# Four RMS norms of a decoder trunk, moved from phases of their own into the phases that multiply their result

**Trace summary.** The page is one execution under the profiler, slowest core; times in us unless marked ns, Lnnn a source line. Parts: engine busy times, 40 slices in busy tenths (PEclk is TensorE's granted clock), DMA queues, the critical chain, the costliest instruction groups (busy, mean ns, idle before and its releaser), DMA issues. The chain is left out here.

```text
span 4678.8 us, 77496 instructions
## 1 busy us (share of the span) xinstructions
PE 3892.4 (83%) x29645; PEld 3336.8 (71%) x29645; DVE 2356.6 (50%) x3054; ACT 1174.4 (25%) x1872; POOL 399.8 (9%) x739
## 2 busy tenths in 40 slices
PE   6887885776777869999896999789898087999899
PEld 5786333444444659999896889677777087999899
DVE  2488888888887224443312444444443524434411
ACT  3223662222222222222202222322221012222300
POOL 0011102333333100000000000000000000000000
PEclk8998997888888789999998999877777598999999
DMA  2465316988887321111222222210100231111122
GB/s 93 153 208 165 112 48 214 311 290 294 288 289 245 113 100 46 46 45 45 65 81 92 74 83 83 81 33 19 37 19 15 78 138 50 45 45 46 44 82 64
DMA packets 212105, 512.41 MB, mean 110 GB/s; under 512 B 34153, under 2 KB 67321, under 8 KB 205298
## 3 DMA queue, kind: packets, MB, share of 16 engines
q1 hardware_dynamic: 148306, 305.03, 19.9%
q0 software_dynamic: 62640, 203.84, 12.5%
q10 hardware_dynamic: 912, 0.28, 0.0%
HBM read 454.87 MB, written 54.56 MB: 109 GB/s over the span
## 5 line engine op out<-in xcount | busy, mean ns | idle before, releaser
L263 PE MATMUL ps<-ffn_hh,up_wh 128*128 128x344 f32 x2112 | 678.6, 321 | 59.8 <-DVE up_wl L255 59.8
L265 PE MATMUL ps<-ffn_hl,up_wh 128*128 128x344 f32 x2112 | 677.0, 321 | 0.0
L264 PE MATMUL ps<-ffn_hh,up_wl 128*128 128x344 f32 x2112 | 676.3, 320 | 0.0
L263 PEld LDWEIGHTS ps<-ffn_hh,up_wh 128*128 128x128 f32 x2112 | 398.8, 189 | 60.9 <-issue 60.9
L265 PEld LDWEIGHTS ps<-ffn_hl,up_wh 128*128 128x128 f32 x2112 | 398.8, 189 | 0.0
L264 PEld LDWEIGHTS ps<-ffn_hh,up_wl 128*128 128x128 f32 x2112 | 398.7, 189 | 0.0
L458 PE MATMUL ps<-down_ah,down_wh 128*128 128x344 f32 x1056 | 342.5, 324 | 31.3 <-DVE down_al L492 18.7
L459 PE MATMUL ps<-down_ah,down_wl 128*128 128x344 f32 x1056 | 339.5, 321 | 0.0
L460 PE MATMUL ps<-down_al,down_wh 128*128 128x344 f32 x1056 | 339.4, 321 | 0.0
L1106 DVE TENSOR_TENSOR pg_prod<-pg_k,pg_q 128x1024 f32<-128x1024 f32 x256 | 313.4, 1224 | 34.6 <-DVE rw_mxt L2141 4.6
L1068 POOL DMA_DIRECT2D pg_v<-in_v_pages x512 | 275.3, 538 | 557.1 <-issue 487.1
(11 more groups left out here) (457 smaller groups left out, 7300.6 us busy)
## 6 DMA issues: line engine op xcount, KB each, us to landing
pg_k<-in_k_pages SPq DMA_DIRECT2D x512, 256.0 KB, 4.5
pg_v<-in_v_pages POOLq DMA_DIRECT2D x512, 256.0 KB, 4.6
up_w<-in_w_ff SPq DMA_DIRECT2D x44, 1034.0 KB, 4.8
odd_w<-in_w_odd SPq DMA_DIRECT2D x33, 526.0 KB, 4.0
scratch_odd_rows<-odd_cv POOLq DMA_DIRECT2D x32, 516.0 KB, 4.4
down_w<-in_w_down SPq DMA_DIRECT2D x32, 448.0 KB, 3.3
dn_x<-scratch_odd_rows SPq DMA_DIRECT2D x8, 1536.0 KB, 7.8
scratch_x<-out_x POOLq DMA_DIRECT2D x16, 516.0 KB, 2.9
```

Source lines behind the costliest of these rows:

```text
L263: pe.matmul(out, wh, xh, start=(k == 0), stop=False)
L264: pe.matmul(out, wl, xh, start=False, stop=False)
L265: mm = pe.matmul(out, wh, xl, start=False, stop=(k == n - 1))
```

**Timings so far.**

| | before |
|---|---|
| median of three runs | 4680.5 us (4674.18 to 4684.39) |
| profiled execution | 4680.36 us, span 4678.8 us |
| TensorE matmul busy | 3892.4 us (83%) |
| VectorE busy | 2356.6 us (50%) |
| ScalarE busy | 1174.4 us (25%) |
| mean granted TensorE clock | 0.892 of full speed |

**Task.**

```python
def rmsnorm(x, g):
    return x * lax.rsqrt(jnp.mean(x * x, axis=-1, keepdims=True) + RMS_EPS) * g

h = rmsnorm(x, norm_mix_even); y = mix_even(h, ...)   # first product: h @ w_in_even
x = x + y
h = rmsnorm(x, norm_ffn[0]);   x = x + conv_ffn(h)    # (silu(conv(h @ w_gate)) * (h @ w_up)) @ w_down
h = rmsnorm(x, norm_mix_odd);  y = mix_odd(h, ...)    # first product: h @ w_in_odd, then a causal conv of width 4
x = x + y
h = rmsnorm(x, norm_ffn[1]);   x = x + conv_ffn(h)
```

**Modification.** The norm phases are gone. A class `Norm` puts their parts into the phases that multiply the result (`qk_phase`, `ffn_up_phase` of both layers, `odd_phase`). Where an earlier phase made x, that phase squares each tile that it has added up (ScalarE) and adds the squares of all eight tiles into one tile `T.acc` (VectorE); the norm then needs one sum over `T.acc`. Only the first norm, over the input, keeps its squares. The first two weight tiles are rounded and split ahead of x and are multiplied row tile by row tile, as each is split. In the odd phase the taps of all tiles are loaded once into a buffer of their own, weight buffers are loaded again as soon as they are split, and a weight tile is rounded and split in the iteration two tiles ahead; qk rounds two tiles ahead likewise. In the down phase x has one buffer in place of two. The matmuls stay the same in number, but for the sums.

The class, and how the first tiles are multiplied:

```diff
+    def sums_pe(self, pe, bank):
+        ps, ones = self.T.ps, self.T.const("ones")
+        if self.sq is None:
+            for c in range(GRP):
+                mm = pe.matmul(ps[:, bank + c, 0:GC], ones, self.T.acc[:, c * GC:(c + 1) * GC], start=True, stop=True)
+            mm.then_inc(self.summed, 1)
+            return
...
+    def products_pe(self, pe, tiles):
+
+        T = self.T
+        for k in range(KT):
+            pe.wait_ge(self.split, k + 1)
+            wk = slice(k * P, (k + 1) * P)
+            for bank, hi, lo, done in tiles:
...
+                    g, out = slice(c * GC, (c + 1) * GC), T.ps[:, bank + c, 0:GC]
+                    pe.matmul(out, hi[:, wk], T.hh[:, k, g], start=(k == 0), stop=False)
+                    pe.matmul(out, lo[:, wk], T.hh[:, k, g], start=False, stop=False)
+                    mm = pe.matmul(out, hi[:, wk], T.hl[:, k, g], start=False, stop=(k == KT - 1))
+                    if k == KT - 1:
+                        mm.then_inc(done, 1)
```

The residual phase (ScalarE, VectorE):

```diff
+            def squares(i, j):
+                for c in range(GRP):
+                    act.wait_ge(added, 6 * i + 3 * j + c + 7)
+                    act.wait_ge(gathered, 6 * i + 3 * j + c + 1)
+                    act.activation(sq[:, (j + c) % 2, :], x[:, j, c * GC:(c + 1) * GC], ACT.Square).then_inc(squared, 1)
+
...
+            def gather(i, j):
+                for c in range(GRP):
+                    dve.wait_ge(squared, 6 * i + 3 * j + c + 1)
+                    part = T.acc[:, c * GC:(c + 1) * GC]
+                    dve.tensor_tensor(part, part, sq[:, (j + c) % 2, :], ALU.add).then_inc(gathered, 1)
+
...
+            with dve.Fori(1, LAST) as i:
                 rest(2 * i + 1, 1)
+                gather(i - 1, 1)
                 add(i, 0)
                 rest(2 * i + 2, 0)
+                gather(i, 0)
                 add(i, 1)
```

The down phase (VectorE, GpSimd):

```diff
             with dve.Fori(0, LAST) as i:
                 add(i, 0)
                 rest(i, 1, 1)
+                gather(i, 0)
                 rest(i, 1, 2)
                 rest(i + 1, 0, 0)
...
+            pool.sem_inc(x_free, 1)
+            if squares_too:
+                pool.memset(T.acc[:, :], 0.0).then_inc(zeroed, 1)
```

The up phase (SyncE), then the odd phase (SyncE, TensorE, ScalarE, VectorE):

```diff
+    norm = Norm(T, sems, f"norm_ffn{l}", x_dram, a[:, FT - KT:FT, :], a[:, FT - KT - 1, :])
...
+            sp.dma_start(w[:, 0, :], w_dram[0]).then_inc(w_in[0], 16)
+            norm.load_sp(sp)
+            sp.dma_start(w[:, 1, :], w_dram[1]).then_inc(w_in[1], 16)
+            with sp.Fori(1, FT // 2) as i:
```

```diff
         def _(sp):
-            with sp.Fori(0, NT // 2) as i:
+            sp.dma_start(w[:, 0, :], io["w_odd"][0, :, 0:PAR]).then_inc(w_in[0], 16)
+            norm.load_sp(sp)
+            sp.dma_start(w[:, 1, :], io["w_odd"][1, :, 0:PAR]).then_inc(w_in[1], 16)
+            sp.dma_start(taps[:, :, :], io["w_odd"][0:NT, :, PAR:PAR + 4 + 3 * NS].rearrange("t p n -> p t n"))\
...
                 for j in range(2):
-                    sp.wait_ge(silu_done, 2 * i + j + 1)
-                    sp.dma_start(w[:, j, :], io["w_odd"][bass.ds(2 * i + j, 1), :, :].rearrange("a p n -> (a p) n"))\
+                    sp.wait_ge(w_split, 2 * i + j - 1)
+                    sp.dma_start(w[:, j, :], io["w_odd"][bass.ds(2 * i + j, 1), :, 0:PAR].rearrange("a p n -> (a p) n"))\
...
+            norm.sums_pe(pe, 0)
+            pe.wait_ge(w_split, 2)
+            norm.products_pe(pe, [(3 * j, wh[:, j, :], wl[:, j, :], product) for j in range(2)])
+            with pe.Fori(1, NT // 2) as i:
+                tile(i, 0)
+                tile(i, 1)
...
+                    act.activation(row[:, j, 3 + c * GC:3 + (c + 1) * GC], ps[:, 3 * j + c, 0:GC], ACT.Copy)\
+                       .then_inc(row_in, 1)
+                if not last:
+                    weights(i + 1, j)
+                act.wait_ge(conv_done, 2 * i + j + 1)
+                act.activation(cv[:, j, :], cv[:, j, :], ACT.Silu).then_inc(silu_done, 1)
...
+                if not last:
+                    rest(2 * i + j + 2, j)
 
             rest(0, 0)
-            with dve.Fori(0, NT // 2) as i:
+            rest(1, 1)
+            norm.split_dve(dve)
+            dve.wait_ge(taps_in, 16)
```

More of the change, by code:

```diff
@@ L9 @@
-from contextlib import ExitStack
+from contextlib import ExitStack, contextmanager
 import concourse.bass as bass
@@ L182, in load_phase @@
     sems.clear()
[L185 to L200, removed]
-            for k in range(KT):
[L202 to L211, removed]
-                if k >= 2:
[L213 to L227, removed]
-                for c in range(GRP):
[L229 to L245, removed]
@@ new lines, with __init__, load_sp, root_act @@
+class Norm:
+    def __init__(self, T, sems, gain, x_dram, x, rinv, sq=None):
+        self.T, self.x_dram, self.x, self.rinv, self.sq, self.g = T, x_dram, x, rinv, sq, T.vec(gain)
+        self.x_in = [sems(f"norm_x_in{k}") for k in range(KT)]
+        self.squared, self.summed, self.logged, self.rooted, self.sq_used, self.scaled, self.rounded, self.split = (
+            sems("norm_" + n) for n in ("squared", "summed", "logged", "rooted", "sq_used", "scaled", "rounded", "split"))
+    def load_sp(self, sp):
+        for k in range(KT):
+            sp.dma_start(self.x[:, k, :], self.x_dram[k]).then_inc(self.x_in[k], 16)
+    def sums_pe(self, pe, bank):
[5 more added lines that the diff above has]
+            return
+        for k in range(KT):
+            pe.wait_ge(self.squared, k + 1)
+            for c in range(GRP):
+                mm = pe.matmul(ps[:, bank + c, 0:GC], ones, self.sq[:, k % 2, c * GC:(c + 1) * GC], start=(k == 0),
+                               stop=(k == KT - 1))
+            mm.then_inc(self.sq_used, 1)
+        pe.wait_ge(self.sq_used, KT)
+        pe.sem_inc(self.summed, 1)
+    def root_act(self, act, bank):
+        act.preload_act_table_set(EXP_LN_SET)
+        if self.sq is not None:
+            for k in range(KT):
+                act.wait_ge(self.x_in[k], 16)
+                if k >= 2:
+                    act.wait_ge(self.sq_used, k - 1)
+                act.activation(self.sq[:, k % 2, :], self.x[:, k, :], ACT.Square).then_inc(self.squared, 1)
+        act.wait_ge(self.summed, 1)
+        act.activation(self.rinv.rearrange("p (c n) -> p c n", c=GRP), self.T.ps[:, bank:bank + GRP, 0:GC], ACT.Ln,
+                       scale=1.0 / D_MODEL, bias=self.T.vec("eps_rms")).then_inc(self.logged, 1)
+        act.wait_ge(self.logged, 1)
+        act.activation(self.rinv, self.rinv, ACT.Exp, scale=-0.5).then_inc(self.rooted, 1)
+    def round_act(self, act):
+        for k in range(KT):
+            act.wait_ge(self.scaled, k + 1)
+            act.activation(self.T.hh[:, k, :], self.x[:, k, :], ACT.Copy).then_inc(self.rounded, 1)
+    def split_dve(self, dve):
+        dve.wait_ge(self.rooted, 1)
+        for k in range(KT + 1):
+            if k < KT:
+                dve.wait_ge(self.x_in[k], 16)
+                dve.scalar_tensor_tensor(out=self.x[:, k, :], in0=self.x[:, k, :], scalar=self.g[:, k:k + 1],
+                                         in1=self.rinv, op0=ALU.mult, op1=ALU.mult).then_inc(self.scaled, 1)
+            if k >= 1:
+                dve.wait_ge(self.rounded, k)
+                dve.tensor_tensor(self.T.hl[:, k - 1, :], self.x[:, k - 1, :], self.T.hh[:, k - 1, :].bitcast(F32),
+                                  ALU.subtract).then_inc(self.split, 1)
+    def products_pe(self, pe, tiles):
+        T = self.T
+        for k in range(KT):
+            pe.wait_ge(self.split, k + 1)
+            wk = slice(k * P, (k + 1) * P)
+            for bank, hi, lo, done in tiles:
+                for c in range(GRP):
+                    g, out = slice(c * GC, (c + 1) * GC), T.ps[:, bank + c, 0:GC]
[4 more added lines that the diff above has]
+                        mm.then_inc(done, 1)
@@ L283, in residual_phase @@
     x_in = [sems("x_in0"), sems("x_in1")]
-    (product, added, stored, x_free, w_rounded, w_split, src_rounded, src_split) = (
-        sems(n) for n in ("product", "added", "stored", "x_free", "w_rounded", "w_split", "src_rounded", "src_split"))
+    (product, added, stored, x_free, w_rounded, w_split, src_rounded, src_split, zeroed, squared, gathered) = (
+        sems(n) for n in ("product", "added", "stored", "x_free", "w_rounded", "w_split", "src_rounded", "src_split",
+                          "zeroed", "squared", "gathered"))
     with ExitStack() as ctx:
@@ L317, in _ @@
                 weights(i, 0)
+                squares(i - 1, 0)
                 weights(i, 1)
+                squares(i - 1, 1)
+            squares(LAST, 0)
+            squares(LAST, 1)
         @block.tensor
@@ L394, in down_phase @@
     NP, LAST = len(PARTS), KT // 2 - 1
-    w_in, x_in = [sems(f"w_in{v}") for v in range(NP)], [sems("x_in0"), sems("x_in1")]
-    (w_rounded, w_split, w_used, a_rounded, a_split, product, added, stored, x_free) = (
+    w_in, x_in = [sems(f"w_in{v}") for v in range(NP)], sems("x_in")
```

(179 more changed lines are left out.)

86 lines of the change are left out of this document (46 added, 40 removed).

**Forecast.** TensorE was taken as the bound where the change acts, standing still during norms. Savings of 99 (three later norms), 18 (first norm) and 45 (odd phase), less 3 for gathering, gave 159: from 4680.5 to 4521 us, range 4480 to 4570.

**Effect.** Change in run time: -2.9%.

The kernel took 4543.4 us, the median of four runs (4540.95 to 4544.44), where the kernel before took 4682.1 beside it: ratio 0.9706, interval 0.9689 to 0.9723, 138.6 us less. Forecast were 4521 us, from 4480 to 4570.

The account below looks back on a forecast made before the run.

Parts of the forecast that it names:

- The norms ahead of the up phases: Up phases of both layers: 40 us saved per norm, 33 net after late next weights; three later norms together 99.
- Two steps: Up-phase norms: products of two weight tiles done about 32 us in; next weights then come 6 to 8 us late.
- The norm ahead of the odd phase: Odd phase: third of the later norms, forecast to save 33 us net, like those ahead of the up phases.
- two weight tiles rounded and split, so the split starts about 9 us in: Three later norms: after sums of a gathered tile, Ln and Exp, x's split starts about 9 us in.
- The first norm: Norm ahead of the qk phase: keeps its squares, hides only loading and products, saving 18 us.
- late weights: Three later norms: first two weight tiles end together, so the next weights come 6 to 8 us late.
- The pauses between odd tiles: Odd phase: weights loaded and split a tile ahead remove TensorE's waits between tiles, 36 us; 45 us taken as saved.
- What gathering costs: Phases that make x: about 3 us per tile in ScalarE's and VectorE's idle time; 3 us lost in all.
- the way to lose: Squares and gathers ahead of weights hold TensorE about 7 us in each of 24 tiles: 168 us, 4690; slower 0.02.

**Why the prediction was right, and where its sum missed.**

**The main cause.** Before the change TensorE did none of its products for 49 to 51 us from the request of x to the first product, at each of four norms (it was busy for 16 of them, with the sums of squares), and it paused for some microseconds between the odd phase's weight tiles. The measured 139 us are cut out of that time, in three ways. With the squares of the later three norms taken in the phases that use them, and not where x is made, the kernel took 4588.0 us, 50 more than the changed kernel by their ratios to the kernel before. With the first two weight tiles multiplied only after the whole split it took 4586.1, 45 more by the same reckoning; about 11 of these are not the overlap but sums in the qk phase that then stand behind a whole tile's products, so some 34 are left (an estimate). The kernel before, with only the odd phase's weights and taps handled the new way, took 4627.3, 49 less. The three add up to about 133, near the 139, each known to some 11 us; no one of them is the gain. What the barriers that fell and the weights asked for ahead of x give by themselves was in no run: little is left for them.

**The norms ahead of the up phases: right, to a few us.** Forecast were 33 us each, and the stretches that hold them won 34.8 and 36.8. Of the first, squares back in their phase lost 20.8 again, and products only after the split 11.7. The split started 8.6 us after the request of x, forecast 9. Two steps were off and cancelled, which was luck: the overlapped products ended 37 us in and not 32, because TensorE could begin only with the first split row, 12.4 us after the request, and took 24.6 us for 144 matmuls, at a granted clock of 0.92; and TensorE waited only 2.7 us for the next weights, not 6 to 8.

**The norm ahead of the odd phase: mis-sized.** The step "two weight tiles rounded and split, so the split starts about 9 us in" failed here: it started 17.8 us in. From the request of x to the third weight tile the kernel before took 75.0 us and the kernel after 52.4, which is 22.6 of the 33 forecast. In the up phase one load brings both weight tiles; in the odd phase the second was asked for behind eight tiles of x and landed 11.1 us later, where the median odd weight load took 4.1. VectorE had to split that tile before it could touch x. With this one load moved ahead of x the split started 8.5 us in, the stretch got 7.8 us shorter, and the kernel took 4529.9 us, 9 less by the ratios, which is within their intervals. The Trainium skill (DMA: Bandwidth & Descriptors, Queues, rings and completion order) says that each DMA engine takes the descriptors of a ring in their order; the trace fits that, with 11.1 us to landing behind x and no wait for this tile once it was asked for ahead of x.

**The first norm: mis-sized, 7.9 us of 18.** The prediction let this norm hide its loading and the first products, and named no term for what follows them. The products of the third weight tile started 14.6 us after the last of the first two's had started; at the other norms 6 to 8 were allowed for late weights. ScalarE in the kernel after shows why (start, length, what it did, idle before):

```profile
64.89 1.06 ACT L847 ACTIVATE qk_rt<-qk_rt 128x1032 f32<-128x1032 f32 x1
71.33 1.06 ACT L265 ACTIVATE qk_wh<-qk_w 128x1024 fp32r<-128x1024 f32 x1 [5.38 <-DMA qk_w<-in_w_qk]
72.29 0.44 ACT L839 ACTIVATE qk_raw<-ps 128x344 f32<-128x344 f32 x1
72.63 0.45 ACT L841 ACTIVATE qk_sq<-ps 128x344 f32<-128x344 f32 x1
```

The third tile's weights could not be loaded until the first tile's result was scaled, as its gain lies in the same buffer; ScalarE, in order, waited 5.4 us for them with the second tile's results unread behind that wait, and TensorE waited 9.4 us for their squares. The odd phase got its taps into a buffer of their own, and the qk phase kept its gain with the weights. That a buffer of its own for the gain would free this time was not tried. Without the overlap this stretch took 190.6 us, against 174.2 with it and 182.1 before the change; about 11 of those 16.4 us are the sums named above, so the overlap itself gave some 5 (an estimate).

**The pauses between odd tiles: right.** Forecast were 45 us; tiles 3 to 33 went from 401.7 to 353.0 us, 48.7. That pace is 0.158 us a matmul, the up phase's.

**What gathering costs: less than forecast, and the way to lose fell.** Forecast were 3 us at phase ends. From the first product to the next request of x the even residual phase took 101.5 before and 101.9 after, the down phase 266.0 and 266.5, the odd residual phase 101.5 and 100.8: 0.2 us in all. The strongest way to end slower was that squares and gathers hold TensorE in each tile. They do not: its waits in these three phases were 14.3, 15.1 and 17.0 us before and 14.2, 14.7 and 17.1 after.

**What lay outside the sum.** Stretches without a norm lost 14.2 us in the profiled execution, 7.2 of them in the attention phase, where VectorE's work was the same and TensorE's clock was not. Windows of that phase, before, after, and with the odd weight load moved:

```profile
429.80:688.60 258.80, 221.26 (x713) 84.17 (x712) 229.62 (x459) 179.15 (x389) 13.11 (x21) 0.94 0.25 79
```

```profile
422.40:688.40 266.00, 231.91 (x713) 89.62 (x712) 230.02 (x460) 178.61 (x390) 13.10 (x21) 0.89 0.26 76
```

```profile
424.80:683.70 258.90, 221.34 (x713) 84.17 (x712) 229.70 (x460) 179.29 (x389) 13.14 (x21) 0.94 0.26 78
```

258.8 us at 0.94, 266.0 at 0.89, and 258.9 at 0.94 again in a kernel that is the same up to there. So the sum by stretches is -7.9 - 34.8 - 70.8 - 36.8 = -150.3, against -159 forecast: two norms gave 20.5 less than their terms, and the up phases' norms and the odd pauses 9.3 more, which hid half of it. This profiled execution gave back 14.2 more, half of it in a phase with a lower granted clock. The kernel with the odd weight load moved has the changed kernel's code in the two stretches without a norm, and they took 1410.3 and 844.6 us there, 0.4 less than before the change: the 14.2 us do not go with the change. What set the clock in that phase stays open, as does the rest of the 14.2 us.

**What to carry to other kernels.**

Where a phase only prepares the next one's operand, look for what the next phase needs besides it: weights, reductions that the producer can gather while it stores, and products that can run row by row. When such pieces move together, the order of the loads decides: ask first for what the first instructions in each queue wait for, since one load of 0.5 MB behind eight of x held the split, and with it TensorE, for 9 us. And a buffer that carries a long-lived parameter beside weights is free only when the parameter is done with; keep the two apart.

**What the runs showed of the hardware that was not expected.**

The attention phase took one of about two times in six profiled executions, whatever had been changed: 258.8, 258.9, 259.2 and 260.6 us at a clock of 0.93 to 0.94, 266.0 and 266.0 at 0.89. A difference of 7 us in one trace is no evidence there.

Here the pauses of TensorE cost more than the idle time that they showed: over 31 tiles of the odd phase 34.5 us were idle, and taking the pauses away gave 48.7, with the granted clock at 0.99 in place of 0.97. Part of the rest is the record and not the chip: a matmul record of 0.32 us at a pace of 0.158 covers up to 0.16 us of each pause (an estimate).
